# Retention stage of a hybrid attention block: three wide products per round whose result nothing reads

## The edit

A new function issues one product of 128 x 128 (the identity) by 128 x 512 (the identity, repeated four times) into a bank that the retention rounds do not use and nothing reads until it is written anew. It is called after each of the three parts of a round. The wait for the last projection's copy out of that bank moves from behind the rounds to ahead of them.

```diff
--- before.py
+++ after.py
@@ -975,6 +975,11 @@
                         mla_transpose(a + T)
 
 
+                def keep_clock():
+
+                    pe.matmul(banks[:, Z_BANK, :].rearrange("p (b n) -> p b n", b=4), ident_r[:],
+                              ident_r[:].unsqueeze(1).to_broadcast([P, 4, P]), start=True, stop=True)
+
                 def ret_transpose(p, t):
                     n = p * T + t
                     pe.wait_ge(S["r_xz"], L * PER["r_xz"] + n + 1)
@@ -1031,16 +1036,19 @@
 
                 pe.wait_ge(S["s_exp"], L * PER["s_exp"] + PER["s_exp"])
                 pe.wait_ge(S["o_free"], L * PER["o_free"] + PER["o_free"])
+                pe.wait_ge(S["z_free"], L * PER["z_free"] + Z_UNITS)
                 for n in range(1, RET_UNITS + 3):
                     if n <= RET_UNITS:
                         ret_transpose((n - 1) // T, (n - 1) % T)
+                        keep_clock()
                     if 2 <= n < RET_UNITS + 2:
                         ret_inner((n - 2) // T, (n - 2) % T)
+                        keep_clock()
                     if n >= 3:
                         ret_output((n - 3) // T, (n - 3) % T)
-
-
-                pe.wait_ge(S["z_free"], L * PER["z_free"] + Z_UNITS)
+                        keep_clock()
+
+
                 ring_empty()
                 pe.wait_ge(S["mix_in"], L * PER["mix_in"] + 16)
                 transpose_rows(mixed_rows[:, 0:4, :], "r_mx", T + 4)
```

## The program it belongs to

```python
def block_of_one_layer(x):
    h = _rms_norm(x, attn_norm)
    (d_q, d_k, d_v, m_cq, m_ckv, m_krope, r_q, r_k, r_v, r_g) = _split_cols(h @ w_in)
    mixed = concat(diff_attention(...), mla(...), retention(r_q, r_k, r_v, r_g, ...))
    x = x + mixed @ w_out
    h = _rms_norm(x, ffn_norm)
    return x + (silu(h @ w_gate) * (h @ w_up)) @ w_down
# two layers, then a last _rms_norm; x is 1 x 1024 x 1024, f32

def _retention(q, k, v, g, gn_w, gn_b, cos, sin):   # 4 heads of 64, chunks of 128 tokens
    ...
    inner = jnp.einsum('bnihd,bnjhd->bnhij', qc, kc) * decay
    inner = jnp.einsum('bnhij,bnjhe->bnihe', inner, vc)

    def step(state, kv_chunk):
        k_i, v_i = kv_chunk
        new_state = (jnp.einsum('bjhd,bjhe->bhde', k_i * zeta[None, :, :, None], v_i)
                     + chunk_decay[None, :, None, None] * state)
        return new_state, state
    ...
    cross = jnp.einsum('bnihd,nbhde->bnihe', qc, prev_states) * xi[None, None, :, :, None]
    o = (inner + cross).reshape(b, s, h, dv)
    # group norm over each head of 64, gain and bias, times silu(g)
```

## Where the time went without the edit

| | us |
|---|---|
| median of 3 runs | 2777.88 (2776.36 to 2779.82) |
| the profiled execution, time / span | 2776.76 / 2775.0 |
| TensorE busy | 2597.4 (94%) |
| VectorE busy | 1560.8 (56%) |
| ScalarE busy | 1107.1 (40%) |
| GpSimd busy | 1039.7 (37%) |
| mean granted TensorE clock | 0.95 |

### Profiler output for the unedited kernel

One profiled execution on the slowest core, in us unless ns is written; L12 is line 12 of the kernel. 1 busy time (PEld: TensorE's weight loads), 2 busy tenths in 40 slices (PEclk: granted clock), 3 DMA queues, 4 the chain that ended last, 5 costly groups with the idle time before them and its releaser, 6 DMA issues. The chain is left out here.

```text
span 2775.0 us, 43012 instructions
## 1 busy us (share of the span) xinstructions
PE 2597.4 (94%) x12940; PEld 2228.0 (80%) x12940; DVE 1560.8 (56%) x3033; ACT 1107.1 (40%) x2567; POOL 1039.7 (37%) x1229
## 2 busy tenths in 40 slices
PE   6999988889999999999989998988998999999997
PEld 5999877767778888888879998776776888888886
DVE  4666554473455445477656765544726544545785
ACT  4444543352532232244444455434515232322444
POOL 3455522183154544301034554222812555442012
PEclk9999999958999999999999999998599999999999
DMA  5111101121223332483331101012022323335633
GB/s 173 28 36 41 30 15 37 38 84 61 103 73 110 106 110 93 148 292 96 103 107 31 34 19 39 6 37 89 32 91 76 111 84 104 110 104 207 231 95 122
DMA packets 238651, 243.06 MB, mean 88 GB/s; under 512 B 27904, under 2 KB 170752, under 8 KB 238464
## 3 DMA queue, kind: packets, MB, share of 16 engines
q1 hardware_dynamic: 238464, 240.83, 27.0%
HBM read 173.14 MB, written 67.63 MB: 87 GB/s over the span
## 5 line engine op out<-in xcount | busy, mean ns | idle before, releaser
L2319 POOL TENSOR_TENSOR fw_a_lo<-fw_a_raw,fw_a_hi 128x512 fp32r<-128x512 f32 x132 | 178.7, 1354 | 520.6 <-DVE fw_s_raw L1913 520.6
L2319 POOL TENSOR_TENSOR fw_s_lo<-fw_s_raw,fw_s_hi 128x512 fp32r<-128x512 f32 x176 | 231.4, 1327 | 54.6 <-ACT fw_s_hi L1422 54.6
L718 PE MATMUL banks<-ht_hi,da_hi 128*128 128x512 f32 x496 | 192.9, 389 | 0.0
L718 PE MATMUL banks<-ht_lo,da_hi 128*128 128x512 f32 x496 | 192.9, 389 | 0.0
L718 PE MATMUL banks<-ht_hi,da_lo 128*128 128x512 f32 x496 | 192.9, 389 | 0.0
L718 PE MATMUL banks<-w_diff_hi,ht_hi 128*128 128x384 f32 x512 | 181.2, 354 | 6.3 <-DVE ht_lo L1609 4.3
L718 PE MATMUL banks<-w_diff_hi,ht_lo 128*128 128x384 f32 x512 | 172.9, 338 | 0.0
L718 PE MATMUL banks<-w_diff_lo,ht_hi 128*128 128x384 f32 x512 | 172.8, 337 | 0.0
L2158 POOL TENSOR_TENSOR qk_rot<-rope_a,rope_b 128x512 f32<-128x512 f32 x64 | 82.6, 1291 | 211.7 <-DVE rope_b L1638 211.7
L1666 DVE TENSOR_REDUCE stats<-banks 128x1 f32<-128x1024 f32 (+3 forms) x192 | 138.3, 747 | 29.8 <-PE banks L919 24.9
L718 PE MATMUL banks<-h_t_hi,fw_s_hi 128*128 128x512 f32 x352 | 139.9, 398 | 12.2 <-DVE h_t_lo L1917 8.2
(11 more groups left out here) (351 smaller groups left out, 7647.5 us busy)
## 6 DMA issues: line engine op xcount, KB each, us to landing
da_raw<-act_scratch SPq DMA_DIRECT2D x154, 256.0 KB, 2.7
fw_a_raw<-in_w_gate_dram SPq DMA_DIRECT2D x88, 256.0 KB, 3.0
act_scratch<-act_s SPq DMA_DIRECT2D x66, 256.0 KB, 3.0
w_diff_raw<-in_w_in_dram SPq DMA_DIRECT2D x24, 512.0 KB, 6.0
fw_a<-in_w_up_dram SPq DMA_DIRECT2D x44, 256.0 KB, 3.2
fw_a_raw<-in_w_up_dram SPq DMA_DIRECT2D x44, 256.0 KB, 2.9
act_scratch<-act_zero SPq DMA_DIRECT2D x44, 256.0 KB, 2.4
act_scratch<-act_one SPq DMA_DIRECT2D x44, 256.0 KB, 2.8
```

What stands on the lines that cost most here:

```text
L718: mm = pe.matmul(bank, lhsT, rhs, start=first and i == 0, stop=last and i == len(pairs) - 1, skip_group_check=resumes)
L2319: pool.tensor_tensor(w[1][:], w[2][:], w[0][:].bitcast(F32), ALU.subtract).then_inc(S["f_lo"], 1)
```

## Forecast, written ahead of the run

TensorE, full at half clock, bounded later retention rounds, with GpSimd's 4.0 to 4.1 us next. Gains of 6 us (rounds) and 2.4 (transposes), against about 2 us of wide products at half clock, netted -6.5 us: 2771 us, range 2763 to 2795.

## On the chip

Slower: a run takes 0.86% more time than it did.

The change made the kernel slower: 2801.93 us median of four runs (2796.93 to 2803.32) against 2777.12 us for the kernel before (2774.06 to 2779.82), ratio 1.0086, 95% interval 1.0069 to 1.0104. The profiled execution has a span of 2799.4 us, 24.4 us over the one of before.

A forecast was written before the change was run, and what follows sets the result against it.

The forecast's parts named there:

- the clock would rise and mostly stay: Retention rounds: wide products close TensorE's gaps and lift its half clock; 0.3 us in about 10 rounds per layer, 6 us.
- a second gain on the same clock: Transposes behind the retention stage start at full clock, 0.22 us falling to 0.15 each: 1.2 us a layer, 2.4 in all.
- That it would stay once risen: Later retention rounds: the raised clock mostly stays, so a round falls from 4.35 us to GpSimd's 4.0 to 4.1.
- The price of the slower side: Later retention rounds at half clock: full TensorE takes 1.3 us more in some 10 rounds of each layer, 26 us.
- its strongest way out: Narrow products count too little, clock stays at half in the retention stage: 26 us more, 2803 us; slower given 0.30.
- the early rounds absorb the products: First retention rounds, where GpSimd also splits output weights and sets the pace: they absorb either 1.3 or 0.67 us.
- What full clock would give: Later retention rounds: TensorE needs 4.35 / 2 + 0.67 = 2.8 us, so the round falls to GpSimd's 4.0 to 4.1.
- GpSimd's floor: Retention rounds: GpSimd's own work, 4.0 us in each, is the limit that a faster TensorE would meet.

## Afterwards

### Why the prediction was wrong

The forecast was a faster kernel, 2771 us in a range of 2763 to 2795. It measured 2801.93 us, ratio 1.0086 (1.0069 to 1.0104).

**The main cause.** In the later rounds of the retention stage TensorE had no slack at half clock, and three wide products per round did not raise the clock. They were bought at the half-clock price: a later round went from 4.56 to 5.95 us, with the granted clock at 0.50 over the whole of it. The first window is of the kernel before, the second of the changed kernel, each over later rounds of the first layer (us of window; busy us and records of TensorE's matmuls and weight loads, VectorE, ScalarE, GpSimd; granted clock; DMA):

```profile
590.00:624.00 34.00, 33.90 (x152) 28.50 (x151) 29.09 (x88) 20.36 (x77) 31.28 (x66) 0.50 0.18 63
```

```profile
589.00:634.00 45.00, 45.00 (x177) 36.59 (x177) 29.14 (x89) 21.46 (x77) 32.40 (x68) 0.50 0.14 48
```

TensorE is busy 33.90 of 34 us before and 45.00 of 45 us after, both at 0.50, so whatever is added to it lengthens the round. The first stage began 0.5 us late and added 12.2 us in its rounds, the second added 14.6; 1.9 us came back between them and 1.0 us behind the second, which makes the 24.4 us by which the spans differ. With the wide products taken out and the moved wait left in, the kernel took 2774.0 us, ratio 0.9996 (0.9986 to 1.0005).

**The step that failed: the clock would rise and mostly stay.** It was read from two places: from transposes without a gap, which raised the clock within 4 us, and from a stretch ahead of the second stage that held full clock with TensorE busy 2.75 us of 4. Neither was like the rounds. The trace of before already had the counter-evidence: TensorE busy 10.00 of 10 us at 0.50 from 605 to 615 us, and 33.90 of 34 us in the window above, so a full busy column did not go with a full clock. The prediction used that row to say that TensorE was full, and not to ask why the clock was still at half. With three products it stayed at half; with six it rose and fell (2783.46 us, ratio 1.0033, 1.0004 to 1.0061); with twelve it was at full in the later rounds (2790.84 us in one run). The forecast hung a second gain on the same clock, 2.4 us from transposes behind the stage that would start at full clock: after the change they still began at 0.50. The Trainium skill, "TensorE: Matmul & The Clock Gate", section "Part 1: The HAM clock gate", says that "the default state is throttled, and activity releases the throttle". The runs agree in that more work released it, six and twelve wide products per round; 45 us of busy record with three did not. How much it takes, and what of a narrow product counts, no run here settles.

**That it would stay once risen** failed by itself. Sixteen wide products at once raised the clock ahead of the seventh round; with three per round behind them it held 24 us in the first layer and fell after TensorE had come to wait for the other engines (busy 5.19 of 7 us), and 17 us in the second, where TensorE had waited little (busy 4.76 of 5 us). With none behind them it fell after 7 us in both layers, though TensorE had no recorded gap up to the fall. So waiting stood ahead of some falls and not of others, and what made the clock fall stays open. The kernel with the sixteen and the three took 2787.36 us, ratio 1.0037 (1.0022 to 1.0053).

**The price of the slower side was right.** The prediction named a clock that stays at half as its strongest way out: 1.3 us in some 10 rounds of each layer, 2803 us. It measured 1.39 us more in a late round (1.34 over eight) and 2801.93 us. The full price was paid in eight rounds of each layer and not in ten; the rounds at the two ends of the stages made up most of the rest. The Trainium skill, "TensorE: Matmul & The Clock Gate", section "Wait — 56ns, not 53.3ns?", gives 426.7 ns from start to start for 512 columns at the slow level and 215.7 ns at the fast one; the traces agree, with 0.42 us between such products of the output projection at half clock in the kernel before and 0.23 us between the same ones at full clock after the change. Yet that outcome had a chance of 0.30 and lay outside the stated range, which ended at 2795.

**That the early rounds absorb the products** was right: three of them took 18.58 us before and 18.20 us after. The rounds ahead of these took 0.4 us less in the first layer and 1.7 us more in the second.

**What full clock would give** had its sizes somewhat off. A round of the kernel before was put at 4.35 us, from 46 records in 10 us, and was 4.56 by its starts. GpSimd's floor was put at 4.0 to 4.1 us; in the later rounds of the kernel before, its first instruction of the group norm's statistics starts every 4.16 us (609.01, 613.17, 617.33, 621.49). TensorE's own work at full clock is more than half of that at half clock: a round without wide products took 2.59 us, where halving 4.56 gives 2.3, and with three wide products 3.39 us, where 2.8 was forecast. Since GpSimd's 4.16 us lay above both, this alone would have changed nothing. What rounds with three wide products at a lasting full clock would have given, no run shows, as the clock did not stay.

### What to carry to other kernels

Filler work to keep TensorE's clock pays only if the clock in fact rises with it; if it does not, and TensorE is full, all of it lands on the path at the slow price (here 25 us for 96 products). Read the clock column beside the busy column: where TensorE is recorded busy all the time at 0.50, "make it busier" is not yet an argument, and a trial with two and four times the filler tells quickly whether the clock can be had at all. Where two outcomes hang on such a step and one has a chance of 0.3, the range must reach it.

### What the runs showed of the hardware

- A busy record of 45.00 of 45 us stood beside a granted clock of 0.50 throughout.
- With the same three wide products per round both levels were seen, by what had gone before: 1.00 behind sixteen wide products at once, 0.50 otherwise and again later. With six per round both were seen too: 10.00 of 10 us busy at 0.50 (585 to 595 us) and at 1.00 (605 to 625 us).
- The clock fell from 1.00 to 0.50 with TensorE recorded busy up to the fall, when only narrow products followed the sixteen wide ones (about 7 us at 1.00, in both layers).
- Near the point where the clock goes either way the time spreads: with six wide products ten runs lay within 29 us (2768.08 to 2797.19), the mean granted clock between 0.961 and 0.975, where ten runs of the kernel with the wait alone lay within 10 us.
- All added products were of the identity by itself, mostly zeros, and the clock rose with six or twelve wide ones per round and with sixteen at once.
